# Turning all four tiles of x as loaded, and multiplying two of them together by weight chunks

## The edit

All four tiles are turned as loaded, tile 1 is loaded ahead of the weights, and tiles 0 and 1 are multiplied chunk by chunk together. The orders on ScalarE, VectorE and GpSimd follow: the low parts of chunks 0, 3 and 5 are on VectorE and those of 1, 2, 4, 6 and 7 on GpSimd; all squares of x on ScalarE come after the first weights; GpSimd folds all sines, VectorE the cosines. `norm_x` is not called in layer 0 any more, `scale_z` takes 512 columns for 256 and `split_v` scales all four tiles.

```diff
-UNSCALED = 2
+UNSCALED = 4
-POOL_FIRST = {0: 1, 1: 1, 2: 2, 4: 2, 6: 2}
-DVE_FIRST = (3, 5, 7)
+POOL_FIRST = {1: 2, 2: 1, 4: 2, 6: 2, 7: 1}
+DVE_FIRST = (0, 3, 5)
 # SyncE
                 sp.dma_start(xs[:, 0, cols], x[0, 0:P, cols]).then_inc(x_half[half], 16)
-                load_first((half,))
             load_x(1)
-            load_first(range(2, 6))
+            load_first(range(6))
             load_x(2)
 # TensorE
                     turn_hidden(layer, 0)
-                    first_w(0, 0)
-                    qkv_part(layer, 0, 0, 0, (0,))
                     turn_hidden(layer, 1)
-                    for k in (1, 2):
-                        first_w(0, k)
-                        qkv_part(layer, 0, 0, 0, (k,))
-                    qkv_part(layer, 0, 0, 1, range(3))
-                    for k in range(3, KC):
+                    for k in range(KC):
                         if k == KC - 1:
                             turn_hidden(layer, 2)
 # ScalarE
+                    act.wait_ge(gain_set, 1)
+                    split_hidden(layer, 0)
                     split_w(layer, 0, 0, (0,))
-                    act.wait_ge(gain_set, 1)
-                    split_half(layer, 0, 0)
+                    split_half(layer, 1, 0)
                     split_w(layer, 0, 0, (1,))
-                    split_half(layer, 0, 1)
-                    split_w(layer, 0, 0, (2,))
-                    split_hidden(layer, 1)
-                    split_w(layer, 0, 0, (3, 4, 5))
-                    square_x(layer, 2)
-                    split_w(layer, 0, 0, (6, 7))
+                    split_half(layer, 1, 1)
+                    split_w(layer, 0, 0, range(2, KC))
+                    split_hidden(layer, 2)
                     square_x(layer, 0)
-                    square_x(layer, 3)
-                    split_hidden(layer, 2)
                     square_x(layer, 1)
+                    split_hidden(layer, 3)
                     read_qkv(layer, 0, 0, 0)
                     read_qkv(layer, 0, 0, 1)
-                    split_w(layer, 1, 1, (0, 1))
-                    split_hidden(layer, 3)
-                    split_w(layer, 1, 1, (2, 3, 4))
+                    for t in (2, 3):
+                        square_x(layer, t)
                     read_qkv(layer, 0, 0, 2)
+                    split_w(layer, 1, 1, range(5))
                     split_w(layer, 1, 1, (5,))
                     read_qkv(layer, 0, 0, 3)
 # VectorE
                     split_hidden(layer, 0)
+                    split_first_w(0, (0,))
                     split_hidden(layer, 1)
                     split_first_w(0, (3, 5))
-                    norm_x(layer, 2)
-                    split_first_w(0, (7,))
                     split_hidden(layer, 2)
-                    norm_x(layer, 3)
-                    fold_tables()
+                    split_hidden(layer, 3)
+                    dve.wait_ge(tables_set, 1)
+                    fold_cosines()
                     split_v(layer, 0, 0, 0)
                     split_v(layer, 0, 0, 1)
-                    split_hidden(layer, 3)
...
-                    split_first_w(1, (3,))
+                    split_first_w(1, (0,))
                     split_v(layer, 0, 0, 3)
                     norm_qk(layer, 0, 3)
-                    split_first_w(1, (5, 7))
+                    split_first_w(1, (3, 5))
 # GpSimd
                     for k, by in POOL_FIRST.items():
-                        if k == 6:
-                            rstd_x(layer, 2)
                         split_w(layer, 0, 0, (k,), by=by)
-                    for t in (0, 3, 1):
+                    pool.wait_ge(tables_in, 64)
+                    pool.tensor_scalar(gains[:, 0, :], gains[:, 0, :], SCALE, None, ALU.mult).then_inc(tables_set, 1)
+                    for t in range(2):
                         rstd_x(layer, t)
+                    pool.wait_ge(tables_set, 1)
+                    half = P // 2
+                    for m in range(2):
+                        for a in range(2):
+                            folded = pool.tensor_tensor(sin_t[:, :, m, a * half:(a + 1) * half], ..., ALU.mult)
+                    folded.then_inc(tables_set, 1)
                     rstd_qk(layer, 0, 0)
                     rstd_qk(layer, 0, 1)
-                    # (two folds of the sines of k stood here)
-                    split_w(layer, 1, 1, (0,))
+                    for t in (2, 3):
+                        rstd_x(layer, t)
                     rstd_qk(layer, 0, 2)
-                    for k, by in tuple(POOL_FIRST.items())[1:]:
+                    for k, by in POOL_FIRST.items():
                         if k == 4:
                             rstd_qk(layer, 0, 3)
                         split_w(layer, 1, 1, (k,), by=by)
```

More of the change, by code:

```diff
@@ L310, in load_second @@
                     load_chunk(w_raw[:, k, :], head_src(0, 1)(k), raw_in[k])
-                sp.wait_ge(wlo_set, 4)
-                sp.wait_ge(wlo_odd, 1)
+                sp.wait_ge(wlo_set, 3)
+                sp.wait_ge(wlo_odd, 2)
                 for k in range(RAW, KC):
@@ L896, in split_first_w, with fold_cosines @@
                                       ALU.subtract).then_inc(wlo_odd, 1)
[L898 to L908, removed]
+            def fold_cosines():
                 for m in range(2):
@@ L1071, in first @@
                     split_hidden(layer, 0)
+                    split_first_w(0, (0,))
                     split_hidden(layer, 1)
                     split_first_w(0, (3, 5))
-                    norm_x(layer, 2)
-                    split_first_w(0, (7,))
                     split_hidden(layer, 2)
-                    norm_x(layer, 3)
-                    fold_tables()
+                    split_hidden(layer, 3)
+                    dve.wait_ge(tables_set, 1)
+                    fold_cosines()
                     split_v(layer, 0, 0, 0)
                     split_v(layer, 0, 0, 1)
-                    split_hidden(layer, 3)
-                    dve.wait_ge(tables_set, 3)
+                    dve.wait_ge(tables_set, 2)
                     dve.wait_ge(cos_set, 1)
@@ L1097, in first @@
                     dve.tensor_scalar(cos_t[:, 0, 0, :], cos_t[:, 0, 0, :], SCALE, None, ALU.mult).then_inc(tables_set, 1)
-                    dve.wait_ge(tables_set, 4)
+                    dve.wait_ge(tables_set, 3)
                     split_v(layer, 0, 0, 0)
@@ L1224, in first @@
                     for k, by in POOL_FIRST.items():
-                        if k == 6:
-                            rstd_x(layer, 2)
                         split_w(layer, 0, 0, (k,), by=by)
-                    for t in (0, 3, 1):
+                    pool.wait_ge(tables_in, 64)
+                    pool.tensor_scalar(gains[:, 0, :], gains[:, 0, :], SCALE, None, ALU.mult).then_inc(tables_set, 1)
+                    for t in range(2):
                         rstd_x(layer, t)
+                    pool.wait_ge(tables_set, 1)
+                    half = P // 2
+                    for m in range(2):
+                        for a in range(2):
+                            folded = pool.tensor_tensor(sin_t[:, :, m, a * half:(a + 1) * half],
+                                                        sin_t[:, :, 1, a * half:(a + 1) * half],
+                                                        bcast(gains[:, m, (1 - a) * half:(2 - a) * half], TILES), ALU.mult)
+                    folded.then_inc(tables_set, 1)
                     rstd_qk(layer, 0, 0)
                     rstd_qk(layer, 0, 1)
[L1233 to L1238, removed]
-                    split_w(layer, 1, 1, (0,))
+                    for t in (2, 3):
+                        rstd_x(layer, t)
                     rstd_qk(layer, 0, 2)
-                    for k, by in tuple(POOL_FIRST.items())[1:]:
+                    for k, by in POOL_FIRST.items():
                         if k == 4:
```

## What the kernel has to compute

```python
for i in range(DEPTH):                      # 2
    hdn = rms_norm(x, norm_g[i])
    proj = hdn @ w_in[i]                    # 1024 x 4096: q, k, v, z
    q, k, v, z = jnp.split(proj, 4, axis=-1)
    # layer 0: q, k = rope(rms_norm(q, gq)), rope(rms_norm(k, gk)); causal softmax attention
    # layer 1: q, k = rms_norm(...); causal attention with a cumulated log-forget bias
    y = merge_heads(attention(q, k, v)) * jax.nn.silu(z)
    x = x + y @ w_out[i]
```

## Where the time went without the edit

| what | value |
|---|---|
| median of three runs | 550.47 us (550.08 to 550.68) |
| the profiled execution: its own time | 551.01 us |
| its span | 548.9 us |
| TensorE matmul busy | 539.3 us, 98% |
| VectorE, ScalarE, GpSimd busy | 406.1, 291.2, 300.2 us |
| TensorE waits, 0 to 80 us: for x by DMA (L417) | 2.7 us, 2 times |
| same: for the constants (L394) | 2.6 us |
| same: for hT_lo (L380), for w_lo (L380) | 0.6, 0.3 us |
| same: for the last normed q/k (L468) | 0.3 us |
| TensorE waits, 80 to 300 us | none |

### One profiled run, no edit

The page is one execution under the profiler, slowest core; times in us unless marked ns, Lnnn a source line. Parts: engine busy times, 40 slices in busy tenths (PEclk is TensorE's granted clock), DMA queues, the critical chain, the costliest instruction groups (busy, mean ns, idle before and its releaser), DMA issues.

```text
span 548.9 us, 9783 instructions
## 1 busy us (share of the span) xinstructions
PE 539.3 (98%) x2963; PEld 498.1 (91%) x2963; DVE 406.1 (74%) x1049; ACT 291.2 (53%) x863; POOL 300.2 (55%) x352
## 2 busy tenths in 40 slices
PE   5999999999999999999999999999999999999998
PEld 4989999999999999888888999999999999998887
DVE  2886999999999999964563778778787878788331
ACT  5846473737383828272454473838373737474400
POOL 4674555555555555452735486757574747476300
PEclk9999999999999999999999999999999999999999
DMA  8914314141313131324413335425141534232121
GB/s 252 256 14 116 116 39 116 38 116 38 115 38 115 43 110 57 96 80 122 114 40 79 96 97 78 113 61 130 46 131 44 121 57 122 72 102 80 36 96 59
DMA packets 78540, 50.09 MB, mean 91 GB/s; under 512 B 4256, under 2 KB 71720, under 8 KB 78512
## 3 DMA queue, kind: packets, MB, share of 16 engines
q1 hardware_dynamic: 78496, 49.74, 33.6%
q10 hardware_dynamic: 16, 0.00, 0.0%
HBM read 47.62 MB, written 2.11 MB: 91 GB/s over the span
## 4 chain that ended last, share of the span: by engine, by line
PE 93%; POOL 2%; ACT 1%; DMA 1%; DVE 1%; SPq 1%; issue 0%; POOLq 0%
PE banks L380 26%; PE banks L382 26%; PE banks L381 26%; PE banks L510 6%; PE banks L496 3%; PE banks L485 2%; PE banks L484 2%; PE banks L483 2%; DMA first_raw<-in_a_w_in_dram 1%; ACT hT_hi L677 1%; POOL w_lo L1180 1%; PE banks L417 1%; POOL rstd L1207 0%; DVE hT_lo L880 0%; PE banks L537 0%
## 5 line engine op out<-in xcount | busy, mean ns | idle before, releaser
L1180 POOL TENSOR_TENSOR w_lo<-w_raw,w_hi 128x512 fp32r<-128x512 f32 x147 | 189.6, 1303 | 82.7 <-ACT w_hi L645 82.7
L380 PE MATMUL banks<-w_hi,hT_hi 128*128 128x384 f32 x512 | 173.9, 340 | 1.2 <-DVE hT_lo L880 0.6
L381 PE MATMUL banks<-w_lo,hT_hi 128*128 128x384 f32 x512 | 171.8, 336 | 0.0
L382 PE MATMUL banks<-w_hi,hT_lo 128*128 128x384 f32 x512 | 171.8, 336 | 0.0
L966 DVE STREAM_TRANSPOSE banks<-qkn 32x256 f32<-32x256 f32 x240 | 109.4, 456 | 3.6
L380 PEld LDWEIGHTS banks<-w_hi,hT_hi 128*128 128x128 f32 x512 | 96.6, 189 | 3.8 <-POOL w_lo L1180 1.7
L381 PEld LDWEIGHTS banks<-w_lo,hT_hi 128*128 128x128 f32 x512 | 96.6, 189 | 0.6
L382 PEld LDWEIGHTS banks<-w_hi,hT_lo 128*128 128x128 f32 x512 | 96.5, 189 | 0.0
L691 ACT ACTIVATE junk<-banks 128x128 bf16<-128x128 f32 x128 | 34.1, 273 | 117.4 <-PE banks L382 117.4
L645 ACT ACTIVATE w_hi<-w_raw 128x512 fp32r<-128x512 f32 x148 | 89.1, 638 | 9.4 <-PE banks L382 5.4
L1032 DVE RECIPROCAL gz<-gz 128x128 f32<-128x128 f32 x64 | 54.4, 910 | 0.7 <-ACT gz L743 0.7
(11 more groups left out here) (120 smaller groups left out, 906.5 us busy)
## 6 DMA issues: line engine op xcount, KB each, us to landing
w_raw<-in_b_w_in_dram SPq DMA_DIRECT2D x64, 256.0 KB, 3.6
w_raw<-in_a_w_in_dram SPq DMA_DIRECT2D x52, 256.0 KB, 2.9
w_raw<-in_w_out_dram SPq DMA_DIRECT2D x32, 256.0 KB, 2.7
first_raw<-in_a_w_in_dram SPq DMA_DIRECT2D x12, 256.0 KB, 5.4
cos_t<-c_rows SPq DMA_DIRECT2D x8, 256.0 KB, 3.7
out_dram<-xs SPq DMA_DIRECT2D x7, 256.0 KB, 2.0
xs<-in_x_dram SPq DMA_DIRECT2D x3, 512.0 KB, 6.8
xs<-in_x_dram SPq DMA_DIRECT2D x2, 256.0 KB, 3.3
```

The costliest lines, as they stand in the source:

```text
L380: pe.matmul(dst, ah, bh, start=first and m == 0, stop=False)
L381: pe.matmul(dst, ah, bl, start=False, stop=False)
L382: mm = pe.matmul(dst, al, bh, start=False, stop=last and m == n - 1)
L1180: pool.tensor_tensor(w_lo[:, slot, k, :], raw, f32(w_hi[:, slot, k, :]), ALU.subtract).then_inc(wlo_set, by)
```

## Expected

The prediction took TensorE to bound the kernel; GpSimd's queue, about +1.2 us less some 0.3 for an earlier tile 2, would start the transposes 0.9 us later, giving 551.3 us, range 549.7 to 552.6.

## On the chip

Change in run time: +0.24%.

The changed kernel takes 551.80 us against 550.58 us before (medians of 20 executions of each). The ratio is 1.0024, with a 95% interval of 1.0016 to 1.0031: slower, by about 1.2 us. Its executions spread more, 550.70 to 553.62 us, where the kernel before has 550.08 to 551.70. The profiled one took 551.16 us (span 549.1 us, TensorE's granted clock 1.00 throughout). In 10 of the 20 the mean granted clock was 1.000, and their median is 551.04 us; in the other 10 it was 0.997, and their median is 552.56 us.

The account below looks back on a forecast made before the run.

Parts of the forecast that it names:

- two sine folds: On GpSimd's queue before the last rstd of q and k: two more sine folds add 1.43 us.
- the rstd of tiles 2 and 3: On GpSimd's queue: these, at up to 1.8 us each by tile 1's three steps, add some 3.0 us together.
- The last chunk of two tiles ends 1.4 us earlier: At the front: with x1 ahead of the weights, its wait goes and both tiles use each chunk as it comes.
- That does not reach the end, since the path goes through GpSimd: Before the first transposes of queries and keys: the 1.4 us front gain is not passed on.
- The other outcome that the prediction named: GpSimd's queue drains sooner as the first squares end earlier; 1.4 us reaches the transposes, for 549.1 us; faster had 0.16.
- Tile 1's squares still end near 24 us: On ScalarE: tile 0's squares, 1.10 us, and a readout follow tile 2's turning, so GpSimd's rstd starts near 24.1 again.
- The queue grows by 1.2 us net, less 0.3 for an earlier tile 2: +0.9 us at the transposes: GpSimd, 12.7 us before: rstd 3.0 and folds 1.43 added; weight split 1.3, idle 0.7, waits and slow operations 1.2 removed.
- TensorE is busy, so only the start of its unbroken run counts, with the clock left out: Steady stretch: TensorE is busy all 27.00 us, so only moving the run's start, 38.62 us, changes the time.
- Per head VectorE gains 0.4 us, inside its slack: Steady stretch: row scaling over 512 columns and two scaled v splits add about 0.4 us, inside 2.57 us of slack.

## Afterwards

### Why the prediction was nearly right, and what it missed

**The outcome and its main cause.** The change made the kernel 1.2 us slower (551.80 for 550.58 us, ratio 1.0024, 1.0016 to 1.0031). The main cause is the queue of small work on GpSimd between the squares of tile 1 of x and the rstd (the reciprocal root) of the last tile's q and k, into which the change moved two sine folds (1.4 us) and the rstd of tiles 2 and 3 of x (1.9 us). TensorE was ready 2.3 us earlier and had to wait for it. With the two folds back on VectorE and all else of the change kept, the kernel took 550.01 us (ratio to the kernel before 0.9990, 0.9981 to 0.9999), against 551.32 us (ratio 1.0021) for the changed kernel in its second series, which ran on another chip; the kernel before had 550.46 and 550.47 us on the two. The rest comes from what this queue makes TensorE do: wait 2.7 us, with which its granted clock fell in 15 of 32 executions.

**The last chunk of two tiles ends 1.4 us earlier.** The direction was right. TensorE was ready for the first transposes of q and k 2.3 us earlier in the first profile (36.08 for 38.34 us) and 1.5 us earlier in the second (36.81 us), in which its first matmuls kept their slow pace longer.

**That does not reach the end, since the path goes through GpSimd.** Right, and shown from both sides. TensorE's wait for the last norm grew from 0.3 to 2.7 us. When tile 3's reading and its rstd were put ahead of the second head's weight splits, the time fell to 550.29 us. The other outcome that the prediction named, a queue that drains sooner and 549.1 us, did not come: the last rstd ended at 37.00 us for 36.82.

**Tile 1's squares still end near 24 us.** Right: GpSimd took them up at 23.86 us, for 24.13 before.

**The queue grows by 1.2 us net, less 0.3 for an earlier tile 2: +0.9 us at the transposes.** From tile 1's squares to the end of the last rstd GpSimd took 13.14 us for 12.69, which is 0.45 us more and not 1.2, and it began 0.27 us earlier, as priced. In the profiled executions the transposes began 0.2 us later (38.81 for 38.62 us). The term that was sized too high is the rstd of tiles 2 and 3: I took 3.0 us for the two, from one that had run slowly at 1.8 us, and they took 1.9 (30.24 to 32.18 us). The four sine folds took 2.83 us, as priced; with two of them taken away the queue was 1.5 us shorter and the transposes began 1.1 us earlier. A second term, not in the sum, is the pace of the first matmuls. They run 0.32 us apart until some moment between 13.0 and 15.1 us that differs between executions, and then 0.17. In the execution of the changed kernel with the later moment the transposes began at 39.55 us. With 18 unused transposes put into TensorE's wait, so that the clock did not fall in any execution, the median was 551.27 us for 550.47 before, +0.8 us at a full clock.

**TensorE is busy, so only the start of its unbroken run counts, with the clock left out.** This is the step that failed. I took the wait as time lost once. In a wait of 2.7 us after steady work the granted clock fell to 0.50 and stayed there for about 6.8 us, in which matmuls took 0.32 us for 0.17. This was the longest fall of 32 executions; by their mean clock the other 14 falls lasted about half as long (an estimate). Executions with a fall had a median of 552.56 us, those without it 551.04 us (ten each); in the second series it was 553.55 and 550.79 us. The fall comes with the wait: none in 11 executions with the wait filled, and three in 6 for the kernel before when two extra subtractions on GpSimd held up its last norm, so that TensorE waited 2.8 us. The Trainium skill, "TensorE: Matmul & The Clock Gate", section "What's actually happening", says that a gate halves the array's clock after idle time and that the moment of a change varies with where the kernel lies in a window that does not start with it. The traces agree in so far as two executions with waits of 2.73 and 2.74 us had 1.00 and 0.50 behind it; that the place in such a window decided between them is shown by no run here.

**Per head VectorE gains 0.4 us, inside its slack.** It gained 0.94 us. Most of it is the scaling of z, which takes 1.09 us over 512 columns for 0.43 over 256. It is inside the slack of 2.57 us all the same: TensorE has no wait after 80 us.

**The forecast time** was 551.3 us, with a range of 549.7 to 552.6, and the measured median is 551.80. That it came so near is in part luck: the queue was sized some 0.7 us too long, and the clock, which costs 1.5 us and more in about half of the executions, was missing from it.

**What stays open.** At a full clock the changed kernel's median is 0.3 to 0.5 us above the kernel before, but with the wait filled, where no execution can drop out into the other kind, 0.8. Either the executions that start later are more often the ones that lose the clock, or the filling has a cost of its own; neither is shown. That a later start belongs to all of them is unlikely, as the 15 times with a lower clock lie in two groups, 552.00 to 552.78 us (eight) and 553.43 to 554.39 us (seven). For the same reason the 1.2 us cannot be split exactly into queue and clock.

### What to carry to other kernels

When one engine is made earlier, look at what it will then wait for: here 2.3 us of TensorE's time turned into a wait for a chain through three other engines. A longer wait of TensorE can cost more than its length, since the clock may fall with it and what follows runs at half the pace: waits of 2.7 and 2.8 us did this here in about half of the executions, and waits of 0.3 to 1.7 us hardly ever (at worst a mean of 0.999). So read the granted clock behind such a wait, and look at several executions, not one. Small preparations belong on the engine that idles in that stretch. After each step taken off the chain look for the next bound; here it was the low parts of the next weights, and they took back what the last step had gained.

### What the hardware showed that I had not expected

- The changed kernel with the same wait (2.73 and 2.74 us) kept a granted clock of 1.00 in one execution and ran at 0.50 for 6.8 us in another. This makes two groups of times with medians 1.5 to 2.8 us apart, and a median of all that lies between them.
- The matmuls of the first microseconds were 0.32 us apart with a granted clock listed as 1.00, which is the spacing that the list shows as 0.50 later. The step to 0.17 came at 13.30 us in one execution of the changed kernel and at 15.07 us in another, and at 13.0 us in the one with the last norm and the weight's low part moved.
- A 128x512 subtraction on VectorE took 0.68 us at its shortest and 1.65 to 1.78 us beside the same kind of subtraction on GpSimd (in the kernel with the last norm put first and all low parts behind it). The Trainium skill, "SBUF — State Buffer", section "SBUF: two separate sides", says that a VectorE operation with two SBUF inputs and a GpSimd operation that reads SBUF take turns at a shared pair of ports, each for its whole instruction. The trace agrees in kind: VectorE's instruction is longer by 1.0 to 1.1 us, a little less than one of GpSimd's at 1.30.
- VectorE's scaling of z, in place in PSUM, went from 0.43 us for 256 columns to 1.09 us for 512, more than double. The columns alone are not it: another product of 512 columns of PSUM with an operand in SBUF, written to SBUF, took 0.69 us in the same stretch. What changed besides is that the second operand is read at every fourth element instead of every second; no run isolates that.
